# Dividing Softmax's shares after they weigh V, and three of the turned copies on VectorE, in a streaming Conformer step

**Profile.** One profiled execution on the slowest core, in us unless ns is written; L12 is line 12 of the kernel. 1 busy time (PEld: TensorE's weight loads), 2 busy tenths in 40 slices (PEclk: granted clock), 3 DMA queues, 4 the chain that ended last, 5 costly groups with the idle time before them and its releaser, 6 DMA issues.

```text
span 389.3 us, 7185 instructions; the slowest of 8 cores (388.1 to 389.3 us)
## 1 busy us (share of the span) xinstructions
PE 374.7 (96%) x2886; PEld 355.7 (91%) x2886; DVE 241.2 (62%) x480; ACT 221.8 (57%) x378; POOL 105.6 (27%) x76
## 2 busy tenths in 40 slices
PE   8999999999999998899999999999999999999992
PEld 7899877899889996699899999999999999999991
DVE  3779984998997987626955445445435452454533
ACT  4595677865666577735875454554544554454431
POOL 2001202123020041000034453454354353444420
PEclk9999999999999999999999999999999999999998
DMA  7998689893989789508556565555555556666613
GB/s 207 318 305 230 176 133 271 209 229 84 253 193 232 170 253 249 104 0 247 188 179 198 165 193 189 172 199 171 180 198 166 192 184 199 186 206 214 179 46 110
DMA packets 23513, 73.74 MB, mean 189 GB/s; under 512 B 3476, under 2 KB 4116, under 8 KB 23352
## 3 DMA queue, kind: packets, MB, share of 16 engines
q1 hardware_dynamic: 19160, 58.06, 48.6%
q0 software_dynamic: 4032, 14.68, 16.8%
q10 hardware_dynamic: 288, 0.53, 0.4%
HBM read 71.07 MB, written 2.45 MB: 189 GB/s over the span
## 4 chain that ended last, share of the span: by engine, by line
PE 70%; DVE 12%; DMA 10%; ACT 4%; issue 2%; SPq 1%; DVEq 0%; POOL 0%
PE s_psum L562 9%; PE s_psum L563 9%; PE s_psum L567 9%; PE a_psum L563 6%; PE a_psum L567 6%; PE a_psum L562 6%; DMA w_hi<-w_units 6%; DVE y L1284 4%; PE r_psum L562 3%; PE r_psum L563 3%; PE r_psum L567 3%; PE o_psum L766 2%; DVE y L1306 2%; DMA gains_xu<-x_u 2%; PE o_psum L563 2%
## 5 line engine op out<-in xcount | busy, mean ns | idle before, releaser
L493 POOL TENSOR_TENSOR w_lo<-w_raw,w_hi 128x1024 fp32r<-128x1024 f32 x32 | 79.9, 2498 | 135.4 <-ACT w_hi L941 135.4
L941 ACT ACTIVATE w_hi<-w_raw 128x1024 fp32r<-128x1024 f32 x81 | 85.3, 1054 | 28.0 <-DMA w_raw<-w_units 27.8
L1237 DVE TENSOR_TENSOR w_lo<-w_raw,w_hi 128x1024 fp32r<-128x1024 f32 x49 | 61.0, 1245 | 28.8 <-ACT w_hi L941 28.8
L562 PE MATMUL s_psum<-f_hi,w_hi 128*128 128x260 f32 x168 | 41.3, 283 | 0.0
L563 PE MATMUL s_psum<-f_lo,w_hi 128*128 128x260 f32 x168 | 41.3, 283 | 0.0
L1284 DVE SCALAR_TENSOR_TENSOR y<-u,cst,y 128x256 f32<-128x256 f32 x80 | 33.8, 480 | 0.7
L512 POOL DMA_DIRECT2D w_lo<-w_units x14 | 12.9, 922 | 74.7 <-ACT w_lo L946 63.7
L563 PEld LDWEIGHTS s_psum<-f_lo,w_hi 128*128 128x128 f32 x168 | 31.7, 189 | 0.0
L562 PEld LDWEIGHTS s_psum<-f_hi,w_hi 128*128 128x128 f32 x168 | 31.5, 188 | 0.0
L1201 ACT ACTIVATE p_hi<-tmp 128x260 fp32r<-128x260 f32 x22 | 9.3, 422 | 31.7 <-DVE tmp L1575 31.7
L1197 ACT ACTIVATE tmp<-tmp 128x260 f32<-128x260 f32 x22 | 9.3, 422 | 27.3 <-DVE tmp L1568 27.3
(11 more groups left out here) (335 smaller groups left out, 1071.8 us busy)
## 6 DMA issues: line engine op xcount, KB each, us to landing
w_raw<-w_units SPq DMA_DIRECT2D x81, 512.0 KB, 3.8
w_hi<-w_units POOLq DMA_DIRECT2D x14, 512.0 KB, 10.1
w_lo<-w_units POOLq DMA_DIRECT2D x14, 512.0 KB, 8.2
comb<-band_bias SPq DMA_DIRECT2D x14, 320.0 KB, 7.2
xh<-x_h SPq DMA_DIRECT2D x4, 482.0 KB, 7.9
xt_halo<-x_t SPq DMA_DIRECT2D x1, 1536.0 KB, 9.2
cache<-cache_kT SPq DMA_DIRECT2D x1, 1024.0 KB, 7.4
cache<-cache_v SPq DMA_DIRECT2D x1, 1024.0 KB, 16.9
```

The lines of the kernel that those rows point to most:

```text
L493: pool.tensor_tensor(w_lo[:, n % SLOTS, :], w_raw[:, n % SLOTS, :], w_hi[:, n % SLOTS, :].bitcast(F32), ALU.subtract).then_inc(lo_done["po ...
L562: pe.matmul(out, wh, hi(k), start=start and k == kts[0], stop=False)
L941: act.activation(w_hi[:, n % SLOTS, :], w_raw[:, n % SLOTS, :], ACT.Copy).then_inc(hi_done, 1)
L1237: dve.tensor_tensor(w_lo[:, n % SLOTS, :], w_raw[:, n % SLOTS, :], w_hi[:, n % SLOTS, :].bitcast(F32), ALU.subtract).then_inc(lo_done["dve ...
```

**Timings so far.**

- time, median of 3 runs: 392.73 us
- span of the profiled execution, slowest core: 389.3 us
- TensorE busy: 374.7 us (96%)
- VectorE busy: 241.2 us (62%)
- ScalarE busy: 221.8 us (57%)
- chain that ended last: PE 70%, DVE 12%, DMA 10%, ACT 4%
- granted TensorE clock, mean of this core: 0.995

**Task.**

```python
def chunk_attend(q, k, v, bias, key_valid):
    s = jnp.einsum('bnqhd,bnkhd->bnhqk', q, k).astype(jnp.float32) * (HEAD_DIM ** -0.5)
    s = s + bias.astype(jnp.float32)[None, None]
    if key_valid is not None:
        s = jnp.where(key_valid[None, :, None, None, :], s, NEG_INF)
    p = jax.nn.softmax(s, axis=-1).astype(v.dtype)
    return jnp.einsum('bnhqk,bnkhd->bnqhd', p, v)

def trunk_layer(x, ...):
    z = rmsnorm(x, g_mix) @ w_in
    q, k, v, u = jnp.split(z, ...)
    o_attn = ...   # chunk_attend over 8 heads of 64; a chunk of 64 frames reads itself and 8 chunks before
    o_conv, new_conv = conformer_conv(u, ...)
    x = x + jnp.concatenate([o_attn, o_conv], axis=-1) @ w_out
    h = rmsnorm(x, g_ffn)
    x = x + (jax.nn.silu(h @ w_gate) * (h @ w_up)) @ w_down
```

**Modification.** The exponentials are turned and weigh V undivided. VectorE inverts the row sums of four turns at once (invert); TensorE spreads the inverses over the feature rows with four more products per pair into the free half of `o_psum` (spread_inverses); ScalarE copies that half to SBUF (copy_inverses); VectorE multiplies (divide), and the high and low parts are taken from the product, one turn later than before. The turned shares of turns 12, 14 and 16 are copied by VectorE. The sample's division is the scale of an existing copy. The wait for `out_lo` ahead of the fillers stays as it was.

```diff
+DVE_COPIES = (12, 14, 16)
...
             def turn(t):
-                pe.wait_ge(normed, t + 1)
+                pe.wait_ge(exped, t + 1)
...
+            def spread_inverses(n):
+                pe.wait_ge(inverted, n + 1 if n < FT - 1 else FT + 1)
+                for p in range(2):
+                    for e in range(2):
+                        t = TURN_OF[4 * n + 2 * e + p]
+                        pe.matmul(o_psum[half(e), OWN + p * P:OWN + (p + 1) * P],
+                                  stats[:, t, 2:3].to_broadcast([P, HD]), ident[:, :], start=True, stop=True)
...
             def weigh(n, parts=(1, 2, 3, 4, 0, 5)):
                 if parts[0] == 1:
-                    pe.wait_ge(t_copied, TURN_OF[4 * n + 3] + 1)
+                    copies_wait(TURN_OF[4 * n + 3])
                     if n:
                         pe.wait_ge(out_lo, n)
+                    spread_inverses(n)
...
+            def copy_inverses(n):
+                act.wait_ge(pv_done, n + 1)
+                act.activation(inv[:, :], o_psum[:, OWN:2 * OWN], ACT.Copy).then_inc(inv_copied, 1)
             def take_high(n):
-                act.wait_ge(pv_done, n + 1)
-                act.activation(oa_hi[:, n, 0:OWN], o_psum[:, 0:OWN], ACT.Copy).then_inc(out_hi, 1)
+                act.wait_ge(divided, n + 1)
+                act.activation(oa_hi[:, n, 0:OWN], o_share[:, :], ACT.Copy).then_inc(out_hi, 1)
...
                 exponential(t + 1)
                 copy_turned(t)
                 if t >= 2 and pv_pair(t - 2) is not None:
-                    take_high(pv_pair(t - 2))
+                    copy_inverses(pv_pair(t - 2))
+                if t >= 3 and pv_pair(t - 3) is not None:
+                    take_high(pv_pair(t - 3))
...
-            def normalize(t):
-                dve.wait_ge(exped, t + 1)
-                link(dve.reciprocal(stats[:, t, 2:3], stats[:, t, 1:2]))
-                pr = shares(t)[:, 0:width(t)]
-                dve.tensor_scalar(pr, pr, stats[:, t, 2:3], None, ALU.mult).then_inc(normed, 1)
+            def invert(t0, t1):
+                dve.wait_ge(exped, t1)
+                dve.reciprocal(stats[:, t0:t1, 2:3], stats[:, t0:t1, 1:2]).then_inc(inverted, 1)
+            def divide(n):
+                dve.wait_ge(inv_copied, n + 1)
+                dve.tensor_tensor(o_share[:, :], o_psum[:, 0:OWN], inv[:, :], ALU.mult).then_inc(divided, 1)
             def take_low(n):
                 dve.wait_ge(out_hi, n + 1)
-                dve.tensor_tensor(oa_lo[:, n, 0:OWN], o_psum[:, 0:OWN], oa_hi[:, n, 0:OWN].bitcast(F32),
+                dve.tensor_tensor(oa_lo[:, n, 0:OWN], o_share[:, :], oa_hi[:, n, 0:OWN].bitcast(F32),
                                   ALU.subtract).then_inc(out_lo, 1)
...
-                normalize(t + 1)
+                if pv_pair(t) is not None:
+                    invert(t - 3, t + 1)
                 if t >= 2 and pv_pair(t - 2) is not None:
-                    take_low(pv_pair(t - 2))
+                    divide(pv_pair(t - 2))
+                if t >= 3 and pv_pair(t - 3) is not None:
+                    take_low(pv_pair(t - 3))
```

More of the change, by code:

```diff
@@ L88 @@
 THREE = 11
+DVE_COPIES = (12, 14, 16)
+ACT_COPIES = [t for t in range(NTURN) if t not in DVE_COPIES]
 BUF = [t % 2 if t <= THREE else (t - THREE + 1) % 3 for t in range(NTURN)]
@@ L202, in build @@
         oa_lo = place(at, "oa_lo", [P, FT, W], F32R)
+        inv = place(at, "inv", [P, OWN])
+        o_share = place(at, "o_share", [P, OWN])
         xh = place([start], "xh", [P, KD, C_U])
@@ L331, in build @@
         x_packed = sem("x_packed")
-        scored, shifted, exped, normed = sem("scored"), sem("shifted"), sem("exped"), sem("normed")
+        scored, shifted, exped, inverted = sem("scored"), sem("shifted"), sem("exped"), sem("inverted")
+        inv_copied, divided = sem("inv_copied"), sem("divided")
         turned, t_copied, pv_done = sem("turned"), sem("t_copied"), sem("pv_done")
+        t_copied_dve = sem("t_copied_dve")
         px_done, px_copied, px_turned = sem("px_done"), sem("px_copied"), sem("px_turned")
@@ L541, in _, with copies_wait @@
         def _(pe):
+            def copies_wait(t):
+                pe.wait_ge(t_copied, sum(i <= t for i in ACT_COPIES))
+                if any(i <= t for i in DVE_COPIES):
+                    pe.wait_ge(t_copied_dve, sum(i <= t for i in DVE_COPIES))
             def hi_wait(n):
@@ L713, in score @@
                 elif t >= 2:
-                    pe.wait_ge(t_copied, turn_before(t) + 1)
+                    copies_wait(turn_before(t))
                 if s == "sample":
@@ L771, in weigh_sample @@
             def weigh_sample():
-                pe.wait_ge(t_copied, SAMPLE_TURN + 1)
+                pe.wait_ge(t_copied, ACT_COPIES.index(SAMPLE_TURN) + 1)
                 pe.wait_ge(cache_in[1], 16)
@@ L809, in out_part @@
                     elif b < 6:
-                        pe.wait_ge(t_copied, max(t for t in range(NTURN) if BUF[t] == b // 2) + 1)
+                        copies_wait(max(t for t in range(NTURN) if BUF[t] == b // 2))
                     else:
@@ L1141, in _ @@
             act.activation(ssum[:, 0:W], ssum[:, 0:W], ACT.Exp, scale=-0.5).then_inc(ln_root, 1)
-            for t in (11, 12):
-                exponential(t + 1)
-                copy_turned(t)
+            exponential(12)
+            copy_turned(11)
+            exponential(13)
             exponential(14)
@@ L1147, in _ @@
             exponential(SAMPLE_TURN)
-            take_high(2)
-            copy_turned(14)
+            copy_inverses(2)
             copy_turned(SAMPLE_TURN)
             exponential(16)
+            take_high(2)
             act.wait_ge(px_done, 1)
-            act.activation(sx[:, :], bank(7)[:, 0:P], ACT.Copy).then_inc(px_copied, 1)
-            copy_turned(16)
+            act.wait_ge(inverted, FT)
+            act.activation(sx[:, :], bank(7)[:, 0:P], ACT.Copy,
+                           scale=stats[:, SAMPLE_TURN, 2:3]).then_inc(px_copied, 1)
             act.wait_ge(px_turned, 1)
@@ L1170, in _ @@
             swish(0)
+            copy_inverses(FT - 1)
             swish(1)
@@ L1475, in _ @@
             shift(0)
-            normalize(0)
             pack_low(AHEAD - 1)
@@ L1505, in _, with copy_turned @@
                     ln_total()
+            def copy_turned(t):
+                dve.wait_ge(turned, t + 1)
+                h, p = divmod(TURNS[t], 2)
+                n, e = divmod(h, 2)
+                dve.tensor_copy(turned_shares(n)[:, e, p:p + 5, p * P:(p + 1) * P],
+                                scores(t)[:, 0:BAND].rearrange("p (j n) -> p j n", j=5)).then_inc(t_copied_dve, 1)
             shift(12)
+            invert(8, 12)
             shift(13)
-            normalize(12)
             negate(W_OUT + 3)
             shift(14)
-            normalize(13)
+            copy_turned(12)
             shift(SAMPLE_TURN)
-            normalize(14)
             negate(W_OUT + 4)
-            normalize(SAMPLE_TURN)
+            divide(2)
+            copy_turned(14)
             shift(16)
+            invert(12, 16)
             take_low(2)
-            normalize(16)
+            invert(16, 17)
+            copy_turned(16)
             dve.wait_ge(ln_root, 1)
@@ L1526, in _ @@
             last.then_inc(ox_lo, 1)
+            divide(FT - 1)
             take_low(FT - 1)
```

**Predicted.** The prediction took TensorE to bound the stage: 1.85 us for spreads, less 0.7 at the first turns, plus 1.0 before score(12), less 0.6 in later turns, about 1.5 us more, giving 394.2 us, range 391.9 to 395.8.

**Effect.** Change in run time: +0.73%.

The changed kernel takes 395.20 us (median of 5 runs, 393.74 to 396.19), against 392.37 us for the kernel before, run beside it: a ratio of 1.0073, 95% interval 1.0046 to 1.0100. That is 2.8 us more.

A forecast was written before the change was run, and what follows sets the result against it.

The forecast's parts named there:

- The wait does not go but grows: Before score(12): the 1.10 us wait moves and grows behind the later low part of pair 1, about 1 us lost.
- The spreads: On TensorE: four spreads of 0.46 us each, which nothing hides, add 1.85 us.
- The first turns: At the first interleaved turns: about 0.7 us of TensorE's waits go.
- The last turns: In the later turns: with normalize gone from the chain from exponential to transpose, about 0.6 us is given back.
- The opposite outcome: TensorE's waits nearly all end, only 1.85 us of spreading stays, about 390.3 us; faster by over 0.2% had chance 0.17.
- The 4.3 us: In the interleaved and last turns together: the time VectorE's work costs because TensorE waits for it, about 4.3 us.

**Why the prediction was right in its direction, and where its sum was off.**

The forecast was 394.2 us, slower by 1.5 us; the kernel takes 395.2 us, slower by 2.8 us. So the sign was right and the sum about half of the loss. The range given, 391.9 to 395.8 us, holds the result by its width: part of the loss is a clock that the sum did not have.

**The main cause is the wait of 2.69 us that the later low part of pair 1 makes ahead of two filler products, and the clock that falls after it.** With that wait put on the divide, which is the last to read the bank that the fillers overwrite, and nothing else altered, the changed kernel takes 1.0015 (0.9998 to 1.0031) of the time of the kernel before, instead of 1.0073 (1.0046 to 1.0100). Conversely, the kernel before with only the high and low parts taken one turn later, without spreads and with its normalize, shows a wait of 2.67 us and takes 1.0061 (1.0034 to 1.0088).

In what follows turns and scores are numbered from 0, score(12) comes behind the two fillers after turn 10, and the stage is attention, from the start of score(0) to the start of the output projection.

- **The wait does not go but grows.** This step held: TensorE waits for the low part, that waits for the high part, and on ScalarE the high part stands behind an exponential of 0.83 us and a copy of 0.68 us. Its size was short. The prediction said about 1.0 us lost at score(12). Measured from the start of turn 10's transposes, score(12) starts 3.86 us later on a core at full clock and 2.27 us before, 1.6 us more. The two fillers take 0.46 us before score(12) follows, where the prediction put 0.25, and each link between the engines adds a little. It expected the exponential and the copy some 0.5 us earlier because VectorE has less to do. They are 0.4 us earlier, but the missing normalize is not needed for that: the exponential starts 54.0 to 54.1 us after score(0) before, 53.6 to 53.8 us in the changed kernel, and 53.7 to 53.8 us in the kernel before with only the two parts taken later.
- **The clock.** The prediction did not have it. After 2.69 us without a product the granted clock is 0.50 (1.2 GHz of 2.4) from 152 to 155 us on core 7, and the first product of score(12) takes 0.67 us instead of 0.42. The clock falls on five of eight cores, on one of them some products later, and the kernel's time is that of the slowest core. Where it falls the stage takes 74.96 to 75.37 us, elsewhere 74.35 to 74.48; with eleven more products that keep TensorE busy through the same wait it falls on no core. The Trainium skill says under "TensorE: Matmul & The Clock Gate", in "Part 1: The HAM clock gate (the "warmup" mystery)", that the array has a half rate of 1.2 GHz, to which idling takes it, and a full rate of 2.4 GHz, which activity gives back. The trace agrees: on core 7 the granted clock is 0.50 behind the idle stretch, and 0.98 from 155 to 158 us with the products running again.
- **The spreads.** The prediction put 1.85 us for the four sets of products that spread the inverse sums, from the 2.3 us of a weighing with five times the columns. A set takes 0.48 us in the trace, and the kernel before with these products alone has a stage 1.7 us longer (73.83 to 73.94 us for 72.11 to 72.20). This term was sized rightly.
- **The first turns.** It put 0.7 us of waits that go. Between the kernel with the spreads alone and the changed one, turn 10's transposes start 0.94 us earlier (53.52 and 52.58 us after score(0)), about what the spreads of the first two pairs cost. The size came out partly by luck: of the two waits that TensorE has at the first turns before, the one of 0.51 us, for a copy by ScalarE, is still there with 0.50 us, and only that of 0.18 us, for a normalize, is gone. The rest is gained in smaller steps: turn 1's transposes start 0.35 us earlier, turn 2's 0.58.
- **The last turns.** It put 0.6 us given back there. From score(12) to the end of the stage the changed kernel at full clock takes 17.91 us (56.44 to 74.35) and the one with the spreads alone 18.09 us (55.79 to 73.88): 0.2 us. The chain from exponential to transpose is shorter, but at full clock score(14) still waits 0.89 us for ScalarE's copy of turn 11's shares, which stands behind an exponential, and the last weighing 0.84 us for the last copy, now on VectorE.

At full clock the terms as measured are 1.7 for the spreads, 0.94 and 0.2 given back and 1.6 for the wait: about 2.2 us, the lengthening of the stage (72.2 to 74.4 us), which they must add up to, being differences along one path. Another 0.5 to 1.0 us comes with the clock. The spreads cost as much as the wait at full clock, but 1.1 us of that is paid back elsewhere, and the wait brings the clock with it. So three sizes were off, the wait too small, the gift of the last turns too large, and the clock left out.

The opposite outcome that the prediction named, that a lighter VectorE ends nearly all 4.3 us of TensorE's waits and the kernel takes about 390.3 us, failed on the same point: VectorE had 6.9 us less to do in the interleaved turns (48.45 to 41.56 us), but the wait that mattered had come to hang on ScalarE's order. The 4.3 us were also misread. They are TensorE's idle time from 96 to 163.5 us, and the trace of the kernel before says what ended it (TensorE's waits on core 0: total us, times, longest):

```profile
PE s_psum L728 <- ACT pT L1104: 1.2, 2, 0.7
PE a_psum L728 <- DVE kp L1398: 1.1, 1, 1.1
PE r_psum L783 <- ACT pTx L1096: 0.8, 1, 0.8
PE o_psum L766 <- ACT pT_last L1104: 0.7, 1, 0.7
PE s_psum L751 <- DVE probs L1437: 0.3, 2, 0.2
```

ScalarE ends 2.7 us of it and VectorE 1.4, of which 1.1 are for the keys of score(12) and only 0.3 for a normalize.

**What to carry to other kernels.**

When a result is taken one step later, look for every wait on its semaphore, above all for those that only guard a buffer: here the fillers needed the last reader of the bank, which was now the divide, and one line still named the old one, at a price of about 0.6% of the time (1.0073 with it, 1.0015 without). Taking work off an engine that others seldom wait for pays only at its own waits; putting products onto the engine that sets the pace costs nearly their full length (1.7 us of 1.9 here). An idle stretch of the matrix engine is priced with the products behind it, which may run at half speed (0.5 to 1.0 us of the stage here), and on the slowest of all cores.

**What the runs showed of the hardware that was not expected.**

An idle stretch of 2.69 us took the clock to half on five of eight cores; in the kernel before with only the high and low parts taken later, one of 2.67 us did on seven of eight; stretches of 1.10 to 1.12 us, as in the kernel before, on none. On core 7 the next two fillers, at 155.53 us, run at full speed again (0.61 us). On core 0 the fall comes later: its first product of score(12) still runs at full speed (0.42 us), the stretch from 150 to 153 us has a granted clock of 0.57, and its stage takes 74.96 us. Why the others among equal cores kept their clock, with the same wait, no run here shows.
